# Router logits of a mixture-of-experts layer: eight row chunks spread over four 32-column strips of TensorE

### What is the reference?

```python
def hier_moe(x, w_group, w_router, w_gate, w_up, w_down):
    xf = x.reshape(-1, d)
    g_prob = jax.nn.softmax(jnp.matmul(xf, w_group).astype(jnp.float32), axis=-1)
    g_idx = jnp.argmax(g_prob, axis=-1)
    ...
    e_logit = jnp.matmul(xf, w_router).astype(jnp.float32).reshape(n, N_GROUPS, EXPERTS_PER_GROUP)
    ...
    top_w, top_i = lax.top_k(e_prob, EXPERT_TOP_K)
    ...
    for e in range(N_EXPERTS):
        hdn = jax.nn.silu(jnp.matmul(xf, w_gate[e])) * jnp.matmul(xf, w_up[e])
        y = y + comb[:, e:e + 1] * jnp.matmul(hdn, w_down[e]).astype(jnp.float32)
```

### What was edited?

The weights are padded with zeros from 20 to 32 columns, and chunk k of `route` writes to PSUM partitions 32(k mod 4) to 32(k mod 4)+31, so four partial sums stand below one another. The copies now take 128 partitions, and the identity of `logits_by_token` becomes `add_strips`, four identities stacked, so that this matmul turns the rows back and adds the four sums. GpSimd sets up `add_strips` and the zeros at the start.

```diff
-        w_logit = sb("w_logit", [P, KT, LOGITS])
+        w_logit = sb("w_logit", [P, KT, STRIP])
+        add_strips = sb("add_strips", [P, LOGITS])
...
-        logit_rows = at_slot[0:LOGITS, :, :, :].rearrange("p c t s -> p (c t s)").bitcast(F32)
+        logit_rows = at_slot[:, :, :, :].rearrange("p c t s -> p (c t s)").bitcast(F32)
...
-            return PO[0:LOGITS, P * t:P * t + P] if t < TT - 1 else S[0:LOGITS, 0, 0:P]
+            return PO[:, P * t:P * t + P] if t < TT - 1 else S[:, 0, 0:P]
...
+            pool.memset(add_strips[:, :], 0.0).then_inc(consts, 1)
+            pool.memset(w_logit[:, :, LOGITS:STRIP], 0.0).then_inc(consts, 1)
...
+            for i in range(STRIPS):
+                strip = slice(STRIP * i, STRIP * i + STRIP)
+                pool.affine_select(out=add_strips[strip, :], in_=add_strips[strip, :], compare_op=ALU.not_equal,
+                                   fill=1.0, base=0, pattern=[[-1, LOGITS]], channel_multiplier=1).then_inc(consts, 1)
...
-                src = PO[0:LOGITS, 0:P * n] if first == 0 else logits_ps(first)
+                src = PO[:, 0:P * n] if first == 0 else logits_ps(first)
...
                         dve.tensor_tensor(w_logit[:, :, :], w_logit[:, :, :], ffn_col[:, :].unsqueeze(2).to_broadcast(
-                            [P, KT, LOGITS]), ALU.mult).then_inc(logit_w_ok, 1)
+                            [P, KT, STRIP]), ALU.mult).then_inc(logit_w_ok, 1)
...
                 for k in range(KT):
-                    last = pe.matmul(logits_ps(t), w_logit[:, k, :], xf_turned[:, k, P * t:P * t + P],
-                                     start=(k == 0), stop=(k == KT - 1))
+                    strip = slice(STRIP * (k % STRIPS), STRIP * (k % STRIPS) + STRIP)
+                    last = pe.matmul(logits_ps(t)[strip, :], w_logit[:, k, :], xf_turned[:, k, P * t:P * t + P],
+                                     start=(k < STRIPS), stop=(k >= KT - STRIPS))
...
                 return pe.matmul(TX[:, LOGITS * t:LOGITS * t + LOGITS], logit_rows[:, P * t:P * t + P],
-                                 ident[0:LOGITS, 0:LOGITS], start=True, stop=True)
+                                 add_strips[:, :], start=True, stop=True)
```

More of the change, by code:

```diff
@@ L35 @@
 LOGITS = GROUPS + EXPERTS
+STRIP = 32
+STRIPS = P // STRIP
 REL_LO = -(KEYS - 1)
 REL_N = KEYS - 1 + P
-CONSTS = 23
+CONSTS = 29
 OVERFLOW = 7
@@ L707, in _ @@
             pool.memset(same_head[:, :], 0.0).then_inc(consts, 1)
-            pool.wait_ge(consts, 10)
+            pool.memset(add_strips[:, :], 0.0).then_inc(consts, 1)
+            pool.memset(w_logit[:, :, LOGITS:STRIP], 0.0).then_inc(consts, 1)
+            pool.wait_ge(consts, 12)
             for half in range(2):
@@ L711, in _ @@
                 pool.memset(same_head[head, head], 1.0).then_inc(consts, 1)
-            pool.wait_ge(consts, 12)
+            pool.wait_ge(consts, 14)
+            for i in range(STRIPS):
+                strip = slice(STRIP * i, STRIP * i + STRIP)
+                pool.affine_select(out=add_strips[strip, :], in_=add_strips[strip, :], compare_op=ALU.not_equal,
+                                   fill=1.0, base=0, pattern=[[-1, LOGITS]], channel_multiplier=1).then_inc(consts, 1)
+            pool.wait_ge(consts, 18)
             pool.affine_select(out=ident_b[:, :], in_=ident_b[:, :], compare_op=ALU.not_equal, fill=1.0, base=0,
```

### What did one profiled run look like?

How to read it: one execution, slowest core, us unless ns; L and a number is a source line. 1 busy time by engine, 2 the same in 40 slices (tenths; PEclk the granted TensorE clock), 3 DMA queues, 4 the chain that set the end, 5 groups by cost and what they waited for, 6 DMA issues and landing times.

```text
span 655.6 us, 10685 instructions
## 1 busy us (share of the span) xinstructions
PE 621.1 (95%) x3652; PEld 512.4 (78%) x3652; DVE 449.6 (69%) x630; ACT 420.8 (64%) x752; POOL 100.9 (15%) x151
## 2 busy tenths in 40 slices
PE   6999999999999988979988999999999999999994
PEld 6997886888778866758886888888888888888751
DVE  5443344353454555645576999999999999999946
ACT  6914544464565555645426788888888888888735
POOL 5212332121200000000116011111111100110044
PEclk9999999999999999989989999999999999999998
DMA  9972533102112030036638999999999999999347
GB/s 309 297 229 88 212 129 98 65 2 65 64 65 78 9 141 34 0 143 251 248 130 207 344 397 400 400 400 401 398 397 397 397 397 399 400 400 404 107 137 281
DMA packets 67574, 152.76 MB, mean 233 GB/s; under 512 B 3636, under 2 KB 15964, under 8 KB 67536
## 3 DMA queue, kind: packets, MB, share of 16 engines
q1 hardware_dynamic: 58544, 121.71, 51.3%
q0 software_dynamic: 8976, 30.54, 12.8%
q10 hardware_dynamic: 16, 0.00, 0.0%
HBM read 135.96 MB, written 17.62 MB: 234 GB/s over the span
## 4 chain that ended last, share of the span: by engine, by line
PE 83%; ACT 6%; DVE 6%; issue 3%; DMA 2%; DVEq 0%; POOLq 0%; POOL 0%; ACTq 0%
PE S L1670 13%; PE S L1672 13%; PE S L1671 13%; PE PJ L1670 9%; PE PJ L1672 8%; PE PJ L1671 8%; PE S L1809 3%; PE PJ L1977 2%; PE PO L1849 2%; PE PO L1853 2%; PE TX L1831 2%; PE S L1731 1%; ACT attn_buf L1052 1%; ACT w_hi L919 1%; PE S L2107 1%
## 5 line engine op out<-in xcount | busy, mean ns | idle before, releaser
L1670 PE MATMUL S<-w_hi,act_hi 128*128 128x512 f32 x384 | 152.4, 397 | 3.2 <-DVE act_lo L1554 1.1
L1672 PE MATMUL S<-w_hi,act_lo 128*128 128x512 f32 x384 | 149.7, 390 | 0.0
L1671 PE MATMUL S<-w_lo,act_hi 128*128 128x512 f32 x384 | 149.5, 389 | 0.0
L1576 DVE TENSOR_TENSOR w_lo<-raw,w_hi 128x1024 fp32r<-128x1024 f32 x90 | 108.7, 1222 | 7.4 <-ACT w_hi L1165 3.0
L1165 ACT ACTIVATE w_hi<-raw 128x1024 fp32r<-128x1024 f32 x90 | 95.4, 1060 | 19.0 <-PE S L1672 19.0
L1670 PEld LDWEIGHTS S<-w_hi,act_hi 128*128 128x128 f32 x384 | 72.2, 188 | 18.0 <-issue 2.0
L1670 PE MATMUL PJ<-w_hi,act_hi 128*128 128x256 f32 (+1 forms) x224 | 76.2, 340 | 9.2 <-DVE act_lo L1350 5.1
L1672 PEld LDWEIGHTS S<-w_hi,act_lo 128*128 128x128 f32 x384 | 72.1, 188 | 15.2
L1671 PEld LDWEIGHTS S<-w_lo,act_hi 128*128 128x128 f32 x384 | 72.2, 188 | 14.0
L1672 PE MATMUL PJ<-w_hi,act_lo 128*128 128x256 f32 (+1 forms) x224 | 70.8, 316 | 0.0
L1671 PE MATMUL PJ<-w_lo,act_hi 128*128 128x256 f32 (+1 forms) x224 | 70.7, 316 | 0.0
(11 more groups left out here) (267 smaller groups left out, 1068.0 us busy)
## 6 DMA issues: line engine op xcount, KB each, us to landing
raw<-in_w_down_dram SPq DMA_DIRECT2D x31, 1024.0 KB, 14.7
attn_buf<-in_w_gate_dram SPq DMA_DIRECT2D x16, 1024.0 KB, 14.7
raw<-in_w_in_dram SPq DMA_DIRECT2D x11, 1024.0 KB, 11.5
raw<-in_w_gate_dram SPq DMA_DIRECT2D x9, 1024.0 KB, 13.1
raw<-in_w_up_dram SPq DMA_DIRECT2D x9, 1024.0 KB, 12.8
attn_buf<-in_w_up_dram SPq DMA_DIRECT2D x8, 1024.0 KB, 14.3
v_buf<-in_w_up_dram SPq DMA_DIRECT2D x8, 1024.0 KB, 13.9
slot_rows<-rows POOLq DMA_DIRECT2D x15, 512.0 KB, 7.1
```

Of the source, the lines that this page charges most:

```text
L1576: dve.tensor_tensor(w_lo[:, b, :], raw_half(m, half), w_hi[:, b, :].bitcast(F32), ALU.subtract).then_inc(piece_lo, 1)
L1670: pe.matmul(dst, lh, rh, start=start, stop=False)
L1671: pe.matmul(dst, lh, rl, start=False, stop=False)
L1672: return pe.matmul(dst, ll, rh, start=False, stop=stop)
```

### How fast was the old version?

| what | before |
|---|---|
| device time, median of 3 runs (lowest, highest) | 655.83 us (654.16, 655.87) |
| the profiled execution, its own time | 657.26 us |
| its span | 655.6 us |
| PE busy | 621.1 us, 95% |
| DVE, ACT, POOL busy | 449.6, 420.8, 100.9 us |
| share of the chain that ended last: PE, ACT, DVE | 83%, 6%, 6% |
| mean granted clock of TensorE | 0.992 |
| last `wout` work of PE ends in the chain at | 319.94 us |
| first operation of VectorE on the logits (L1457) starts at | 327.44 us |
| 60 dummy transposes before the first gathered rows are turned | 334.14 us, for 8.26 us |

### Faster or slower?

The kernel now needs 0.76% less time.

| what | before | after |
|---|---|---|
| device time, median (lowest, highest), 6 runs each | 655.34 us (654.16, 655.87) | 650.73 us (649.01, 652.53) |
| ratio after/before, 95% interval | | 0.9924 (0.9907 to 0.9941) |
| span of the profiled execution | 655.6 us | 648.7 us |
| PE busy | 621.1 us | 614.6 us |
| POOL busy | 100.9 us | 103.0 us |

What follows compares the result with a forecast made beforehand. TensorE was taken to set the pace where the change acts, with VectorE a second limit. 655.8 - 1.05 (first call) - 3.0 (behind the last projection piece) = 651.8; allowing 0.4 for the expert loop's loads gives 652.2 us, range 650.8 to 654.8.

Steps and rivals of the forecast that it cites:

- the first call: First call of the logit product: four strips make it 0.8 us instead of 1.85, directly saving about 1.05 us.
- 0.4 us taken off for the expert loop: Expert loop, behind the choice of experts: its loads give back 0.4 us of the saving, raising 651.8 to 652.2 us.
- the part behind the last projection piece: From last projection piece to start of choice, 7.5 us: TensorE needs 4.4, VectorE about 4.5, so it shrinks by 3.0.
- That two strips overlap: Logit product: neighbouring records in different column strips overlap, as in the attention's mixes, 68 ns a record against about 116.
- The fear that each change of strip would lengthen a record to 145 ns: Logit product: no overlap, each strip change costs a refill, 145 ns instead of 116, 657.7 us; chance of slower 0.04.
- The cost of a call with four strips: Logit product: 35 to 68 ns a record, about 50, so one call takes 0.8 us instead of 1.85.
- Turning back, copies, set-up: Around the logit product: turn-back keeps 1.01 us, copies keep their length, extra GpSimd set-up precedes 5.8 us of its idling.
- the 8.26 us of dummy transposes: Behind the choice of experts: the dummies' 8.26 us hang on the start of the choice and move with it.

### Why was the prediction right about the way and wrong about the size?

**Main cause.** The four logit calls of TensorE stood in the chain one after another, 1.85 us each, and with the chunks spread over four column strips a call costs 0.57 us. That shortens the way from the first call to the first operation on the logits from 12.35 to 7.87 us, 4.48 us, and the medians fall by 4.6 us. With the weights still padded and the rows still turned back by the stacked identity, but all chunks in one strip, a call took 1.86 us and the kernel 655.91 us against 655.52: the gain is the overlap of the strips.

The forecast was 652.2 us in a range from 650.8 to 654.8 us, and 650.73 us was measured. The gap of 1.5 us is made, in the main, of four small terms: 0.4 us taken off for the expert loop, 0.23 us of the first call, 0.20 us of the part behind the last projection piece, and 0.5 us because it started from 655.83 us, the median of three executions, while that of six is 655.34. The rest, 0.1 us, is what the medians fell beyond 4.48 us.

**That two strips overlap: right.** It was read from the attention's mixes, which alternate between two 64-column halves at 68 ns a record against 116 ns. With two strips in the logit product the records cost 1.00/16 = 63 ns. The fear that each change of strip would lengthen a record to 145 ns fell with it.

**The cost of a call with four strips: a step that failed.** The prediction took 50 ns a record, the middle between 35 and 68, and 0.8 us a call. It measured 0.57/16 = 36 ns, the very end of its own span. The evidence for the middle was weak: nothing in the mixes' 68 ns pointed to a floor that would stay with more strips. The starts of the mixes' twelve records say so in the trace of the kernel before: six pairs, 6 or 7 ns apart within a pair, the pairs 108 to 112 ns apart after a first step of 160 ns. The logit product goes the same way: four records start within 20 ns, the next four 109 ns after them (133 ns the first time). One, two and four strips gave 1.86, 1.00 and 0.57 us, so nearly the full halving each time. The Trainium skill, TensorEngine Tiling (Array Packing), section Theoretical Speedup, gives up to four times for a small dimension of at most 32. This trace agrees that this is an upper bound: 1.85/0.57 = 3.2 times. The first call gave 1.28 us where 1.05 was counted. The other three calls, though faster than forecast too, gave nothing more, for the reason that follows.

**What lies behind the last projection piece: right, and slightly mis-sized.** The prediction counted 4.4 us of TensorE and, as a second limit, 4.5 us of VectorE, 3.0 us less than the 7.5 before. VectorE was indeed the limit, and took 321.68 - 317.38 = 4.30 us, 3.20 less. At 0.57 us each the three calls there are 1.28 + 1.28 + 1.18 = 3.7 us shorter, and some 0.5 us of it were not gained: the add, the squares and two scalings of 1.28 us end no earlier, however fast TensorE is. With chunks alternating over two strips TensorE was still the limit there: VectorE waited 0.53 us for it, and that kernel took 651.97 us.

**Turning back, copies, set-up: right.** The turning back stayed at 1.01 to 1.07 us and the large copy at 0.47 us with 128 instead of 20 partitions. GpSimd was busy 2.1 us more, at the start and long before the logits. That moved next to nothing: the kernel with neighbouring chunks in the same strip, which has all of this set-up, reached the first call at 313.02 us, and the kernel before with 12 dummies fewer, which has none of it, at 312.79.

**The 0.4 us taken off for the expert loop: a step that failed.** It had no row behind it, and no run shows it. In the three kernels with more than one strip the medians fell by about what the way from the first call to the logits lost: 3.6 us for 3.44 with two strips, 4.3 for 4.45 with neighbouring chunks in the same strip, 4.6 for 4.48 in the kernel after. The profiled executions cannot decide over 0.4 us: from the first operation on the logits to the end they took 328.2 us before, 328.8 with one strip, 329.3 with two, 328.9 with neighbours in one strip, all with slow dummies, and 327.0 in the kernel after with fast ones. Without this deduction and with the two measured sizes the sum is 1.28 + 3.20 = 4.48 us, near the measured 4.6; the prediction had 3.65. Taken from 655.34 us these 4.48 us give 650.86, so even with every size right the result would have stood at the lower end of the range, 650.8 us.

**What the prediction did not see: the clock.** It took the 8.26 us of dummy transposes, which bridge the gather of the chosen rows, as fixed. They were 60 transposes partly at half clock: from 334.4 to 337.7 us the granted clock was 0.50, while the 60 that took 6.75 us in the kernel after ran at 1.00. This and a second difference make up what the profiled spans differ by beyond 4.48 us: 1.2 us behind the logits, and 1.28 us ahead of the first call. There the kernel before had another stretch at 0.50 between 290.0 and 293.3 us, and the kernel after one between 238.1 and 241.5 us. The four other profiled kernels had none in the 300 us ahead of the first call and reached it at 312.7 to 313.2 us, against 315.09 before and 313.81 after. That the dummies were fast in the kernel after is no effect of the change that the runs would show: with neighbouring chunks in the same strip the same fast calls came with the slow dummies, 8.26 us. In the kernel before, 12 dummies fewer saved 1.5 us (0.7 to 2.4), so these dummies, at half clock, did end after the gather.

Open is how often an execution of either kernel meets the half clock in this place, as the stretches are known for one execution of each. The mean granted clocks give no sign that the kernel after meets it less: 0.990 to 0.997 with a median of 0.9935 over its six executions, 0.990 to 0.997 with a median of 0.994 over the 20 of the kernel before. Open too is why the clock did not fall there in the profiled execution after: TensorE had waited 1.4 us for VectorE just before in both kernels.

### What carries over to other kernels?

A matmul with few output columns that stands on the chain is worth splitting over column strips, if the sum of the partial results can be had free, as here in a matmul that was needed anyway; count the spacing of one strip times the records of each strip, here 109 ns times 4, and the small part that stays, here 0.13 us. Then look for the next limit: here VectorE took over between two and four strips. And compare profiled spans piece by piece before crediting a change with their difference, since one stretch at half clock moves more than a microsecond.

### What did the runs show of the hardware that I had not expected?

- The overlap does not need neighbouring instructions to be in different strips. With chunks 0 and 1 in the first strip, 2 and 3 in the second, and so on, four records still started within 40 ns and a call took 0.59 us. Within a group of four the starts were 13 ns apart instead of 7. The Trainium skill, TensorE: Matmul & The Clock Gate, section The mechanism, says of matmuls that they start in program order without reordering; by that, with the 109 ns between starts in one strip, the call would by estimate have cost about 1.4 us (13 times 109 ns). The measurement decides: it did not, at least for float32 matmuls that stand as two records each.
- One strip takes a record every 109 ns whether the other strips work or not: 16 records in one strip took 1.86 us, 8 in each of two 1.00 us, 4 in each of four 0.57 us.
- 128 partitions by 384 elements were copied from PSUM by ScalarE in 0.47 us, against 0.48 us for 20 partitions.
- Dummy transposes meant to fill a wait can themselves end last. At full clock 60 of them took 6.75 us and ended 0.1 us before the gathered rows landed; with a stretch at half clock among them they took 8.26 us.
